# Four-layer hybrid decoder step: first pages loaded before the attention, output products begun inside it and inside the RG-LRU, and semaphore clears moved

**Profiler page.** How to read it: one execution, slowest core, us unless ns; L and a number is a source line. 1 busy time by engine, 2 the same in 40 slices (tenths; PEclk the granted TensorE clock), 3 DMA queues, 4 the chain that set the end, 5 groups by cost and what they waited for, 6 DMA issues and landing times. The chain is left out here.

```text
span 2481.7 us, 47678 instructions
## 1 busy us (share of the span) xinstructions
PE 2303.1 (93%) x17886; PEld 1910.9 (77%) x17886; DVE 1258.0 (51%) x1979; ACT 1096.9 (44%) x1868; POOL 728.4 (29%) x811
## 2 busy tenths in 40 slices
PE   7988999999789999999968999979898989999997
PEld 7955666666588999999968889969796666666667
DVE  5033556555444666766674165771402445555552
ACT  4055544544334544454553256661303644445431
POOL 2134322222130222332232325542212432322311
PEclk9998999999899999999978999989899989999998
DMA  4010433334331111111102111101203043433432
GB/s 150 24 45 22 130 97 110 113 106 117 113 119 53 45 54 54 39 50 53 47 26 104 43 43 50 45 22 42 77 26 113 1 118 105 112 105 105 118 128 102
DMA packets 104278, 187.62 MB, mean 76 GB/s; under 512 B 15722, under 2 KB 84332, under 8 KB 102916
## 3 DMA queue, kind: packets, MB, share of 16 engines
q1 hardware_dynamic: 104068, 184.81, 23.8%
HBM read 164.84 MB, written 19.92 MB: 74 GB/s over the span
## 5 line engine op out<-in xcount | busy, mean ns | idle before, releaser
L1486 POOL TENSOR_TENSOR latents_t_lo<-pages_t,latents_t_hi 128x256 fp32r<-128x256 f32 x256 | 187.2, 731 | 551.2 <-ACT latents_t_hi L1701 550.5
L1843 DVE TENSOR_REDUCE sums<-w_uq 128x8 f32<-128x512 f32 x256 | 175.2, 684 | 280.7 <-ACT w_uq L1709 280.2
L1709 ACT ACTIVATE w_uq<-ps 128x512 f32<-128x512 f32 x256 | 152.8, 597 | 215.0 <-PE ps L1564 214.0
L1564 PE MATMUL ps<-w_uk_hi,latents_t_hi 128*128 128x512 f32 x512 | 236.8, 463 | 10.4 <-POOL latents_t_lo L1486 10.4
L2127 PE MATMUL ps<-src_hi,w_hi 128*128 128x344 f32 x720 | 243.6, 338 | 2.9 <-ACT normed L2283 2.6
L2127 PE MATMUL ps<-src_hi,w_lo 128*128 128x344 f32 x720 | 234.7, 326 | 0.0
L2127 PE MATMUL ps<-src_lo,w_hi 128*128 128x344 f32 x720 | 234.5, 326 | 0.0
L1564 PE MATMUL ps<-w_uk_hi,latents_t_lo 128*128 128x512 f32 x512 | 204.1, 399 | 0.0
L1564 PE MATMUL ps<-w_uk_lo,latents_t_hi 128*128 128x512 f32 x512 | 204.1, 399 | 0.0
L1718 ACT ACTIVATE latents<-ps,bias,rq 128x256 f32<-128x256 f32 (+7 forms) x128 | 106.0, 828 | 135.7 <-DVE bias L1857 121.1
L1578 PE MATMUL ps<-residual,normed 96*128 96x512 f32 (+3 forms) x384 | 156.4, 517 | 9.1 <-ACT w_uq L1709 6.2
(11 more groups left out here) (351 smaller groups left out, 5577.5 us busy)
## 6 DMA issues: line engine op xcount, KB each, us to landing
pages_t<-in_pages_t SPq DMA_DIRECT2D x256, 208.0 KB, 2.6
pages<-in_pages SPq DMA_DIRECT2D x256, 128.0 KB, 2.1
w_slots<-in_w_hgrn SPq DMA_DIRECT2D x30, 512.0 KB, 3.5
w_slots<-in_w_mla_in SPq DMA_DIRECT2D x18, 512.0 KB, 3.6
x_home<-residual SPq DMA_DIRECT2D x2, 4128.0 KB, 15.9
w_slots<-in_w_rg SPq DMA_DIRECT2D x14, 512.0 KB, 3.4
residual<-in_x SPq DMA_DIRECT2D x8, 516.0 KB, 7.6
residual<-in_x SPq DMA_DIRECT2D x1, 4128.0 KB, 13.9
```

Of the source, the lines that this page charges most:

```text
L1486: nc.gpsimd.tensor_tensor(lat_lo[:, g % DEPTH, :, :].rearrange("p k t -> p (k t)"), ring[:, g % RING, 0:KVL], lat_hi[:, g % DEPTH, :, :].r ...
L1564: mm = nc.tensor.matmul(keys(g), x[:, e, k, :], y[:, k, :], start=(n == 0), stop=(n == len(products) - 1))
L1709: nc.scalar.activation(sq[:, g % 2, :], keys(g), ACT.Square).then_inc(squared, 1)
L1843: nc.vector.tensor_reduce(ss[:, b % 2, p, :], sq[:, g % 2, :].rearrange("p (h d) -> p h d", h=H), AX.X, ALU.add).then_inc(ssum, 1)
```

**Starting point.**

| what | value |
|---|---|
| median of 3 runs | 2482.38 us (2480.08 to 2482.55) |
| the profiled execution's own time | 2483.46 us |
| its span | 2481.7 us |
| TensorE (PE) busy | 2303.1 us, 93% of the span |
| VectorE / ScalarE / GpSimd busy | 51% / 44% / 29% |
| mean granted TensorE clock | 0.959 of full speed |
| DMA, mean over the span | 76 GB/s |

**Computes.**

```python
x = x + (mixer(rmsnorm(x) @ w_in) * silu(gate)) @ w_out

# MLA: the 1024 prompt tokens attend to each other, causally, 8 heads;
# each of the 8 sample tokens attends to 16 cached pages of 128 latents
kv = einsum('bnc,chd->bnhd', ckv, w_ukv); k = rmsnorm([k_nope, k_pe]); p = softmax(q @ k.T * scale); o = p @ v

# RG-LRU: conv of width 4, two gates per head, then a linear recurrence over the tokens
u = sqrt(-expm1(2 * log_a)) * (i * y)
_, hs = associative_scan(lru_combine, (a, u), axis=1)
out = (hs * silu(gate)) @ w_out
```

**Patch.**

- The causal mask, the page table and the first eight pages are loaded in `mla_heads`, which waits for them at its end. In the attention the clearing of the probabilities comes after GpSimd's second page, and the ScalarE table load after the first two page splits.
- The attention loads the first two output weights, splits them and the gated values as the heads close, and runs 39 products of output blocks 0 and 1. The samples' value products run before the last turns instead of at the end.
- The RG-LRU runs 126 instead of 54 products ahead. VectorE takes two of GpSimd's operations of the last head; ScalarE makes high parts 2 to 7 instead of 3 to 7.
- Semaphores are cleared at the start of four named stages, with no barrier of all engines behind it, instead of at the end of any stage that leaves fewer than 64 free.
- HGRN's first two weights land in the query latents' memory; HGRN's next two loads wait for the rests of these.

```diff
 class Stage:
     def __exit__(self, *a):
         done = self.ctx.__exit__(*a)
         Stage.used += self.sems
-        if len(self.nc.free_semaphores) < MOST_SEMS:
-            self.nc.clear_and_free_semaphores(Stage.used)
-            self.nc.all_engine_barrier()
-            Stage.used = []
         return done
     def block(self):
+        if self.clear:
+            self.nc.clear_and_free_semaphores(Stage.used)
+            Stage.used = []
         return self.ctx.enter_context(self.nc.Block())
...
 # mla_heads, sync
+            sp.dma_start(m.causal[:, :], dram["causal"]).then_inc(pages_landed, 16)
+            sp.wait_ge(table_landed, 16)
+            for g in range(RING):
+                page = m.page_number(sp, g, tok_t.shape[0])
+                sp.dma_start(m.ring[:, g, :], tok_t[bass.ds(page, 1)].rearrange("a p f -> p (a f)")) \
+                  .then_inc(pages_landed, 16)
+            sp.wait_ge(pages_landed, 16 * (RING + 1))
             sp.wait_ge(stored, 48)
...
 # mla_attention, sync
             for group in range(NS * PAGES // GROUP):
-                transposed(group)
+                if group >= RING // GROUP:
+                    transposed(group)
+                if group == 8:
+                    for u in range(2):
+                        sp.dma_start(out_ring.ws[:, u, :, :], w_out[u]).then_inc(w_out_landed, 16)
...
 # mla_attention, tensor
+                if G == NG_:
+                    sample_values()
                 turns(3)
...
+            pe.wait_ge(w_out_lo, 2)
+            pe.wait_ge(parts_lo, NG)
+            pe.wait_ge(exped, 2 * NG_)
+            ahead(1, 0, NG)
+            ahead(1, 1, NG - 1)
+            pe.wait_ge(samples_gated, 1)
+            ahead(0, 1, NG - 1)
+            pe.wait_ge(parts_lo, NG + 1)
+            ahead(0, 2, NG - 1)
...
 # mla_attention, scalar
+                if G in (20, 21):
+                    weight_part(G - 20)
+                if G in (10, 18, 26):
+                    high_part(G // 8 - 1, slice(0, SEQ), G // 8 * 2)
+                if G == 30:
+                    high_part(NG - 1, slice(0, 512), 2 * NG - 1)
...
 # mla_attention, vector
+                if G in (11, 19, 27):
+                    low_part(G // 8 - 1, slice(0, SEQ), G // 8)
+                if G == 31:
+                    low_part(NG - 1, slice(0, 512), NG)
+            low_part(slice(0, NG), slice(SEQ, T), NG + 1)
+            low_part(NG - 1, slice(512, SEQ), NG + 2)
...
 # rglru_heads, tensor
-            for kk in range(AHEAD):
+            for kk in range(KD - 1):
                 pe.wait_ge(out_lo_done, kk + 1)
                 for m in range(2):
                     for t in range(NT):
                         ring.piece(c, m, kk, t)
...
 # rglru_heads, vector, last head
-                    out_lo(BY_DVE)
+                    out_lo(2)
+                    dve.wait_ge(root_done, h + 1)
+                    dve.wait_ge(iy_done, h + 1)
+                    nc.vector.tensor_tensor(a2[:, :], a2[:, :], iy[:, :], ALU.mult).then_inc(u_done, 1)
+                    out_lo(3)
+                    out_lo(4)
...
+                if following is None:
+                    out_lo(5)
+                    dve.wait_ge(gs_done, h + 1)
+                    nc.vector.tensor_tensor(out[:, h, :], hs[:, :], graw[:, u, :], ALU.mult).then_inc(og_done, 1)
+                    out_lo(6)
+                    out_lo(7)
```

More of the change, by code:

```diff
@@ L39 @@
 PAGE_ROW = KVL + PAGE + ROPE
+GROUP = 4
+RING = 2 * GROUP
 SCALE = QK ** -0.5
@@ L75, in __init__ @@
         self.x = sb("residual", [P, KD, T])
+        h_at = (nc.sbuf_base + 31) // 32 * 32
         self.h = sb("normed", [P, KD, T])
+        parts = nc.alloc_sbuf_tensor_at("gate_parts", [P, KD // 2, 2, T], F32R, offset=h_at)
+        self.parts = parts[:, :, 0, :], parts[:, :, 1, :]
         self.ident = sb("ident", [P, P])
@@ L86, in eps @@
         return self.const[0:rows, C_EPS:C_EPS + 1]
-MOST_SEMS = 64
 LN_EXP_SET = 6
@@ L107, with __init__ @@
     used = []
-    def __init__(self, c):
-        self.nc = c.nc
+    def __init__(self, c, clear=False):
+        self.nc, self.clear = c.nc, clear
         self.ctx = ExitStack()
@@ L205, with __init__ @@
     base = (4, 0)
-    def __init__(self, st, kt=KD):
+    def __init__(self, st, kt=KD, parts=None):
+        self.kt = kt
         self.ws = st.sb("w_slots", [P, 2, kt, P])
@@ L210, in __init__ @@
         self.w_lo = st.sb("w_lo", [P, 2, kt, P], F32R)
-        self.hi = st.sb("src_hi", [P, kt, T], F32R)
-        self.lo = st.sb("src_lo", [P, kt, T], F32R)
+        if parts is not None:
+            self.hi, self.lo = parts
+        else:
+            self.hi = st.sb("src_hi", [P, kt, T], F32R)
+            self.lo = st.sb("src_lo", [P, kt, T], F32R)
         self.summed = set()
@@ L220, in piece, with streamed_projection @@
             c.nc.tensor.matmul(c.ps[:, self.base[m] + t, 0:TT], a[:, m, k, :], b[:, k, cols],
-                               start=(k == 0 and n == 0), stop=False)
-def streamed_projection(c, w, blocks, kt, src, drain, norm_layer=None, early=None, x_back=None, x_in=None, x_out=None, ring=None):
+                               start=(k == 0 and n == 0), stop=(k == self.kt - 1 and n == 2))
+def streamed_projection(c, w, blocks, kt, src, drain, norm_layer=None, early=None, x_back=None, x_in=None, x_out=None, ring=None, clear=False):
     nc = c.nc
-    with Stage(c) as st:
+    with Stage(c, clear=clear) as st:
         buffers = ring
@@ L279, in _ @@
             if x_out is not None:
-                for m in range(2, blocks):
-                    sp.wait_ge(w_lo_done, m - 1)
+                for m in range(2 + ready, blocks):
+                    sp.wait_ge(w_lo_done, m - 1 - ready)
                     sp.dma_start(ws[:, m % 2, :, :], w[m]).then_inc(w_landed[m % 2], 16)
@@ L297, in _ @@
             if early is not None:
-                for n, w_next in enumerate(early):
-                    sp.dma_start(c.early[n], w_next).then_inc(early_landed, 16)
+                for slots, w_next in early:
+                    sp.dma_start(slots, w_next).then_inc(early_landed, 16)
                 sp.wait_ge(early_landed, 16 * len(early))
@@ L450, in block_of, with output_projection @@
     return buf[:, bass.ds(m, 1), :].rearrange("p b (a t) -> p (b a) t", a=NT)
-def output_projection(c, w, kt, src, next_layer, x_back=None, x_in=None, x_out=None, ring=None, early=None):
+def output_projection(c, w, kt, src, next_layer, x_back=None, x_in=None, x_out=None, ring=None, clear=False, early=None):
     streamed_projection(c, w, KD, kt, src, lambda m, psum: c.nc.vector.tensor_tensor(
         block_of(c.x, m), psum, block_of(c.x, m), ALU.add), next_layer, x_back=x_back, x_in=x_in,
-                        x_out=x_out, ring=ring, early=early)
+                        x_out=x_out, ring=ring, clear=clear, early=early)
 class Mla:
@@ L478, in __init__, with page_number @@
         self.x_back = st.sem("x_back")
+    def page_number(self, sp, g, pages):
+        return sp.value_load(self.table[0:1, g:g + 1], min_val=0, max_val=pages - 1)
     def load(self, sp, dram, j):
@@ L497, in keep @@
         self.qall = st.sb("all_queries", [P, NS, NKV + 1, COLS])
+        self.ring = st.sb("pages_t", [P, RING, PAGE_ROW])
+        self.table = st.sb("page_table", [1, NS * PAGES], I32)
+        self.causal = st.sb("causal", [P, P])
 class Decays:
@@ L795, in mla_heads @@
     nc, dram = c.nc, c.dram
-    with Stage(c) as st:
+    with Stage(c, clear=True) as st:
         NTILE = QT + 1
@@ L874, in mla_heads @@
         stored = st.sem("stored")
+        table_landed = st.sem("table_landed")
+        pages_landed = st.sem("pages_landed")
         block = st.block()
@@ L895, in _ @@
             sp.dma_start(m.wuv[:, :, :], dram["w_uv"][j]).then_inc(w_landed, 16)
+            sp.dma_start(m.table[:, :], dram["page_table"]).then_inc(table_landed, 16)
             if spill is not None:
@@ L905, in _ @@
             sp.dma_start(dram["o_kpe"][j][SEQ:T], kpe[0:NS, QT, :]).then_inc(stored, 16)
+            sp.dma_start(m.causal[:, :], dram["causal"]).then_inc(pages_landed, 16)
+            sp.wait_ge(table_landed, 16)
+            tok_t = dram["pages_t"][j]
+            for g in range(RING):
[3 more added lines that the diff above has]
+            sp.wait_ge(pages_landed, 16 * (RING + 1))
             sp.wait_ge(stored, 48)
@@ L1234, in attention_plan, with mla_attention @@
     return page_slots, tails
-def mla_attention(c, m, j, x_home):
+def mla_attention(c, m, j, x_home, out_ring, w_out):
     nc, dram = c.nc, c.dram
     with Stage(c) as st:
-        GROUP = 4
-        RING = 2 * GROUP
         NG_ = H // 2 * QT
@@ L1252, in mla_attention @@
         probs_t = st.sb("probs_t", [P, 4, 512])
-        causal = st.sb("causal", [P, P])
+        causal, ring = m.causal, m.ring
         nmax = st.sb("nmax", [P, 2])
@@ L1261, in mla_attention @@
         nat = st.sb("pages", [P, PAGES, KVL])
```

(110 more changed lines are left out.)

**Predicted.** TensorE, busy 93% of the span, was taken to bound the kernel, with holes at changes of stage. The terms 8.6 + 16 + 5.5 - 2.5 = 27.6 us less gave about 2454.5 us; predicted 2454 us, range 2445 to 2465.

**Effect.** Faster: a run takes 1.3% less time than it did.

The changed kernel takes 2448.77 us (median of 4 runs, 2443.10 to 2455.99) against 2481.61 us before (4 runs): 32.8 us less, ratio 0.987 with a 95% interval of 0.9841 to 0.9898. Its profiled execution took 2443.10 us, the shortest of the four, with a span of 2441.3 us; the one before took 2483.46 us, above all its timed runs. So the two traces differ by 40.4 us where the medians differ by 33, and sizes read from them need the times beside them.

What follows compares the result with a forecast made beforehand.

Steps and rivals of the forecast that it cites:

- Starts of the attentions: Start of both attentions: TensorE's 5.2 us wait for the first page shrinks to its split, about 1 us; 8.6 us gained.
- End of the RG-LRU: RG-LRU's end: 72 more products fill the 9.6 us hole, a new wait of 3 to 4 us remains; 5.5 us gained.
- Ends of the attentions: End of both attentions: early splits and 39 products fill two 9.1 us waits, some 6.4 and 7.6 us; 16 with restart.
- the 1.7 us of stage change: End of layer 0's attention: 1.7 us between VectorE's last gate and the next table load was to stay.
- the wait of 1 us for the third block's weights: Ends of the attentions: about 1 us stays for block 2's weights, still loaded only in the new stage.
- a slow restart: Ends of the attentions: the slow restart behind a long idle time, worth about 2 us, may go too.
- Against it: Loss: one clear more, and splits added to ScalarE, VectorE and GpSimd within the attention; 2 to 3 us, summed as 2.5.
- the rival: Attention's 256 pages: added splits and waits stall the page pipeline, 0.13 us per page, 33 us, 2488 us; chance of slower 0.03.

**Why the prediction was right, and where it was not.**

The forecast was 2454 us, 27.6 us less, in the range of 2445 to 2465; 2448.77 us was measured, 32.8 us less (in a second set of runs 2451.1, 31.7 less). Its mechanism holds: TensorE bounds the kernel, and the change closes holes in its work at changes of stage. That is the main cause: TensorE's idle time fell from 178.6 to 149.2 us in the traces, at the places named. The other 11.0 us between the traces are busy time, with as many matmuls at a mean granted clock of 0.968 against 0.959.

Built up by kernels, the gain divides into 5.8 us for the moved clears (with the samples' products placed earlier and HGRN's weights in other memory), 13 to 15 us for early pages and the RG-LRU's part together (about 13 from 2474.3 to 2461.6 us, about 15 when each is taken against the kernel before that was measured beside it), and 10.4 us for the part at the end of the attentions (2461.6 to 2451.1). No single part is the cause of it all, and no run has the early pages alone: their share is read from traces.

**Starts of the attentions, 8.6 us forecast.** Of a wait of 5.2 us for the first page, only its split was to stay. That was right. From the heads' last product to the first page's, TensorE took 6.60 and 6.86 us before and 1.86 us twice after: 9.7 us in the traces. The wait for the first page is 0.5 us, the split of one page, where 1 us was expected. The Trainium skill's "DMA: Bandwidth & Descriptors", section "Rules for kernel authors", advises issuing a DMA early, computing meanwhile and waiting late, so that its fixed cost overlaps; the trace agrees, with 5.2 us of wait before and 0.5 after.

**End of the RG-LRU, 5.5 us forecast.** The hole there was to be filled by more products run ahead, at the price of a new wait. That was right in its mechanism: the 9.6 us hole fell to 0.3 and a new wait for the third output block's weights came, forecast as 3 to 4 us and measured as 4.0. Left out was what follows that wait: products at half speed (a granted clock of 0.50) for 6 us, 0.86 us for three where 0.47 is usual, 2.7 us in all. In the trace the stretch from the last gates' products to the projection's end gained 4.4 us, from 112.9 to 108.5. That the wait is the cause of the slow products was shown by running 90 products ahead and not 126: both vanish and the stretch takes 101.3 us. The kernel then takes 2443.3 us instead of 2451.1, a difference whose size is uncertain, as the ranges of the runs overlap (2436.5 to 2449.4 and 2442.5 to 2455.9).

**Ends of the attentions, 16 us forecast.** Weights and values split early and products run ahead were to fill most of two holes of 9.1 us. The holes closed further than foreseen, to 0.3 us each: the 1.7 us of stage change that were to stay in layer 0 and the wait of 1 us for the third block's weights aren't in the change's trace. Without the clear's barrier 7.7 us stay, with the weights and values split early besides 3.2, with the products 0.3, so the splits are the largest share, 4.5 us. But the size of the gain is unsure. Undoing this part makes 19.4 us in the traces and 10.4 in the times; adding it alone to the kernel with the moved clears gains 6.1 us. Seen in the latter trace, 17.2 us of filled holes lose 9.2 to the attention's last stretch, from the last page on, in which TensorE ran at a granted clock of 0.77 and took 29.2 and 29.1 us; with the same instructions it takes 24.1 us at 1.00. The prediction had counted a slow restart as a thing that only goes away.

**Against it, 2.5 us forecast as a loss for one clear more and for the added splits: the clear is the step that failed.** The clears moved to the stages' starts without the barrier, with the two small moves named above, make the kernel not slower but 5.8 us faster (2480.1 to 2474.3 us, ratio 0.9970 to 0.9988). About 1.3 us of it lies at each of three stage ends, the RG-LRU's among them, which the two small moves don't touch: what lay on the path was the clear with its barrier at a stage's end. The forecast's other terms held a part of this gain already (no clear left in layer 3, the RG-LRU's hole filled whole), so its sign cannot be priced as a full 8 us of difference.

The splits did cost what they were given. These are TensorE's waits in the attentions' last stretches, before and after the change (total us, times, longest us):

```profile
PE ps L1505 <- ACT scores_t L1678: 3.1, 2, 1.6
PE ps L1601 <- DVE probs_t L1865: 1.8, 2, 0.9
```

```profile
PE ps L1533 <- ACT scores_t L1721: 4.2, 2, 2.1
PE ps L1629 <- DVE probs_t L1928: 3.0, 2, 1.5
```

The totals are 4.2 and 3.0 us in all five traced kernels that split early and 3.1 and 1.8 in all three that don't: 2.3 us. In the first wait ScalarE splits half a block (0.62 us) before it comes to the scores, in the second VectorE does (0.69 us) before the probabilities. The pages between are not slowed: from first to last page the attention took 396.7 to 398.0 us in the traces with the splits, 396.7 to 398.3 without. So the rival, that the added splits stall the page pipeline (2488 us), is refuted by these traces.

That the sum came within some 5 us is in part luck: what the clears gave beyond the forecast, the slow products behind the RG-LRU's wait and the attentions' ends, 10.4 us in the times instead of 16, partly cancel.

What stays open: how often the executions without a trace run the attention's last stretch at the lower clock, and whether the longer waits make it fall more often. In the traces the stretch is below 1.00 in five of ten cases with the early splits and in five of six without. The eight runs of the change lie between 2442.5 and 2456.0 us; the two longest have a mean granted clock of 0.962 and 0.963, the two shortest 0.968, but runs of 2451 us have 0.966 to 0.968, and what slows these isn't shown.

**What to carry to other kernels.**

Where one engine is busy 93% of the span, look for its holes at stage boundaries, and split a hole into what must be loaded, split and synchronised: each part can be moved into the stage before, and moving the preparation (4.5 of 9.1 us here) can be worth more than moving the products (2.9). Running ahead can go too far: leave enough products for the next stage to cover that stage's first load, as 90 products ahead did where 126 left a wait of 4.0 us. Work moved into a stage is paid there too: the early splits lengthen TensorE's waits by 2.3 us. A clear of semaphores with its barrier is work on the path as well, here about 1.3 us at a stage's end.

**What the runs showed of the hardware.**

The same stretch, the attention's last from its last page to the spread of the inverse row sums, ran with the same instructions at a mean granted clock of 1.00, 0.93, 0.77 and 0.66 in different traces, in 24.1, 25.0, 29.1 and 32.4 us. In it stand short idle times of TensorE, in the slowest case first these three (timeline, in brackets the idle time and what ended it):

```profile
638.42 0.66 PE L1533 MATMUL ps<-ident,scores_t 128*128 128x128 f32 x4 [2.09 <-ACT scores_t L1712]
641.24 0.38 PE L1538 MATMUL ps<-ident,max 128*8 128x128 f32 x1 [0.75 <-DVE max L1837]
642.24 0.59 PE L1542 MATMUL ps<-diag,ones 8*128 8x8 f32 x2 [0.62 <-DVE diag L1843]
642.76 3.78 PE L1606 MATMUL ps<-residual,normed 96*128 96x512 f32 x4
```

Four score products took 3.78 us there and 1.98 us in the same place of the change's trace, where the idle times were of like length (2.09, 1.16 and 0.62 us): the two levels of the clock, 1.2 and 2.4 GHz, and nothing in these rows tells beforehand which it will be. The same kernel ran this stretch at 0.66 in the first layer and at 1.00 in the last. The Trainium skill's "TensorE: Matmul & The Clock Gate", section "A second HAM failure mode: psum-queue depth-cycling", describes a bf16 kernel in which short idle times between groups of matmuls are frequent enough that the clock swings between its levels; the slowest of these traces agrees, with a granted clock of 0.50 from about 640 to 649 us and again from about 657 us on, while the stretches of 24.1 us stayed at 1.00 with such idle times.
